# One decay product per diagonal block of a bidirectional state-space scan: step sizes moved into the exponents

## The chip, the cores and the metric

The kernel runs on one core of one Trainium2 chip, in one launch. The metric is the device time of that core in microseconds. TensorE (PE, its weight loads PEld), VectorE (DVE), ScalarE (ACT), GpSimd (POOL) and SyncE (SP) run their own instruction lists in order and meet at semaphores.

## The reference, cut to what matters

An encoder of two layers over 256 tokens of width 1024. Each layer has a differential attention beside a bidirectional Mamba-2 scan, then a PEER mixture that gathers expert rows. The change touches the scan alone:

```python
def ssd_scan(x, dt, a_neg, bm, cm):
    ...
    xs = (x.astype(jnp.float32) * dt[..., None]).reshape(b, c, q, g, r, p)
    a = (dt * a_neg).reshape(b, c, q, g, r).transpose(0, 3, 4, 1, 2)
    ...
    a_cs = jnp.cumsum(a, axis=-1)
    decay_in = jnp.exp(segsum(a))
    cb = jnp.einsum('bclgn,bcsgn->bgcls', cc, bc)
    y_diag = jnp.einsum('bgrcls,bcsgrp->bclgrp', cb[:, :, None] * decay_in, xs)
    ...
```

It runs once forward and once on the reversed sequence, and the results are added: `y = y_fwd + y_bwd + d_skip * x`. There are 32 heads in 8 groups of 4 (one B and one C per group), and the sequence is two blocks of 128 tokens. `y_off`, the part that crosses from one block to the other, is in this kernel a further 128 x 128 block of the same kind.

## The kernel before, in words

Everything is fp32 and the order of every engine is written out by hand. In the stage of the scan, TensorE makes the z projection in ten half chunks (`beside`, and two ahead of it; line 424, 16 matmuls each) and between them works on the groups: `c_times_b(g)` (line 545) makes the 256 x 256 products of C and B in bank 4, and line 581 multiplies the finished decay blocks of group g with x.

For one group, `m_mat` holds six blocks of 128 x 128 for each of the four heads, in two buffers by the parity of g: t = 0, 1 are the forward diagonal blocks of the two token blocks, t = 2, 3 the backward ones, t = 4, 5 the two cross blocks (forward 0 to 1, backward 1 to 0). They come about as follows.

- GpSimd loads the rows of the cumulative sums, broadcast to all partitions, into `fbuf` (line 1470, one load for each group and direction, three buffers).
- VectorE, in `differences(g, ts)` (line 1183), subtracts the column `f_col` and cuts at zero, one tensor_scalar for each head; ScalarE, in `block_exps` (line 827), takes the exponential of a whole t. The cross blocks are exponentials of `fbuf` with a bias, made by ScalarE alone (`cross_exps`, line 839).
- VectorE, in `decay_times_cb(g)`, masks the diagonal products of C and B out of PSUM with the triangles (lines 1190, 1191, `cbm`), multiplies t = 0 to 3 with them (line 1196), and last the cross blocks (line 1199) with the part of `cbm` that ScalarE copies in `cross_cb(g)` (line 847). The last product signals `m_ready`, for which TensorE waits ahead of line 581.
- The triangles zero the other half of a diagonal block. Two sets of x stand by, `x_fwd` and `x_bwd`, each x times the step sizes of its direction (line 1165, out of the transposes in banks 4 to 7). Each y block is the sum of three products: forward diagonal, backward diagonal, and a cross block.

ScalarE also does the Silu of the z tiles (`aside`, line 821; the last four are sigmoids, line 800), which needs another activation table than the exponential, so that two table loads of 1.28 us lie around it. Its order for group g+1 is: cross_exps t = 4, block_exps t = 0, 1, aside, cross_exps t = 5, block_exps t = 2, 3, cross_cb, square of group g-1 (line 860). VectorE's order in turn g of its loop is: differences(g+1) t = 0, 1; `skip_and_gate(g-1)` (lines 1206, 1211: skip term, product with z); differences(g+1) t = 2, 3; decay_times_cb(g+1); `scaled(g-2)` (line 1216, z times the norm's gain). GpSimd adds the squares up (line 1457).

Of the kernel before, what the change touches and what calls it, by code (L numbers as in the profile page):

```python
# [51 lines left out]
PARTS = [(0, 0, 1), (0, 1, 1), (0, 2, 2), (0, 4, 2), (0, 6, 2), (1, 0, 2), (1, 2, 2), (1, 4, 2), (1, 6, 2)]  # L52

# [71 lines left out]
def encoder_kernel(nc, x, positions, consts, params, w_stream, w_dt, keys_t, norm2_rows, final_row,  # L125
                   peer_uv, out):
    with ExitStack() as ctx:
# [54 lines left out]
        x_fwd, _ = place(at - 2 * HEADS * SEQ * 4, "x_fwd", [P, TB, INNER])  # L182
        attT, _ = place(at, "attT", [P, KD, SEQ])
        x_bwd, _ = place(at, "x_bwd", [P, TB, INNER])
# [6 lines left out]
        cbm, at = place(at, "cbm", [P, 2, 6, P])  # L191
# [89 lines left out]
        cums_done = sem("cums_done", 1)  # L281
        cums_copied = sem("cums_copied", 1)
# [27 lines left out]
        cboff_copied = sem("cboff_copied", GROUPS)  # L310
        cb_masked = sem("cb_masked", GROUPS)
# [65 lines left out]
        def _(pe):  # L377
# [5 lines left out]
            for L in range(DEPTH):  # L383
# [156 lines left out]
                def c_times_b(g):  # L540
                    if g > 0:
                        wait(cb_masked, g, L)
                        wait(cboff_copied, g, L)
# [20 lines left out]
                for g in range(GROUPS):  # L564
# [7 lines left out]
                    for l in range(TB):  # L572

                        terms = [(0, 0, x_fwd), (2, 0, x_bwd), (5, 1, x_bwd)] if l == 0 else \
                                [(1, 1, x_fwd), (3, 1, x_bwd), (4, 0, x_fwd)]
                        for j in range(2):
                            for n, (t, s, xs) in enumerate(terms):
                                for u in range(2):
                                    r = 2 * j + u
                                    h = HPG * g + r  # L580
                                    ins = pe.matmul(two(5 + p)[u * SP_:(u + 1) * SP_, j, l * P:(l + 1) * P],  # L581
                                                    xs[:, s, h * SP_:(h + 1) * SP_], m_mat[:, p, t, r, :],
                                                    start=(n == 0), stop=(n == 2))
# [122 lines left out]
        def _(act):  # L706
# [21 lines left out]
            for L in range(DEPTH):  # L728
# [52 lines left out]
                for h in range(HEADS):  # L781
                    p = h % 2
                    if h + 1 < HEADS:
                        exps(h + 1)
                    if h >= 1:
# [37 lines left out]
                def block_exps(g, ts):  # L823

                    for t in ts:
                        wait(diff_ready, 4 * g + t + 1, L)
                        act.activation(m_mat[:, g % 2, t], m_mat[:, g % 2, t], ACT.Exp).then_inc(dec_exp.sem, 1)

                def cross_exps(g, t):
# [8 lines left out]
                    for r in range(HPG):  # L838
                        ins = act.activation(m_mat[:, g % 2, t, r, :], fbuf[:, slot, r, b, :], ACT.Exp,  # L839
# [3 lines left out]
                def cross_cb(g):  # L843
                    wait(cb_masked, g + 1, L)
                    if g >= 2:
                        act.wait_ge(m_ready.sem, m_ready.at(L, g - 1))
                    act.activation(cbm[:, g % 2, 4:6, :], bank[4][:, P:3 * P].rearrange("p (t l) -> p t l", t=2), ACT.Copy)\
                        .then_inc(cboff_copied.sem, 1)
# [124 lines left out]
        def _(dve):  # L973
# [38 lines left out]
            for L in range(DEPTH):  # L1012
# [116 lines left out]
                for h in range(HEADS):  # L1129
# [3 lines left out]
                    if h + 1 < HEADS:  # L1133
# [15 lines left out]
                step(dve.tensor_copy(f_col[:].rearrange("p b n -> p (b n)"), bank[3][:, 0:128]))  # L1149
                dve.tensor_tensor(off_b[:, 0:SH], bank[3][:, 128:128 + SH], f_col[:, 0, 0:SH], ALU.subtract)  # L1150
                dve.tensor_tensor(off_b[:, SH:2 * SH], bank[3][:, 192 + SH:192 + 2 * SH], f_col[:, 1, SH:2 * SH],
                                  ALU.subtract).then_inc(cums_copied.sem, 1)

# [17 lines left out]
                blocks = bank[4][:].rearrange("p (a l) -> p a l", l=P)  # L1171

                def differences(g, ts):
# [3 lines left out]
                    for t in ts:  # L1177
# [402 lines left out]
```

## Time and profile before

| what | value |
|---|---|
| median of 3 runs | 2359.17 us (2358.14 to 2359.28) |
| the profiled execution | 2360.61 us, its span 2357.8 us |
| TensorE busy over the span | 2055.4 us (87%) |
| VectorE busy | 1347.5 us (57%) |
| ScalarE busy | 758.7 us (32%) |
| GpSimd busy | 565.6 us (24%) |
| mean granted TensorE clock | 0.987 |

The span runs from the first to the last instruction. Busy shares are means over stages that differ: the scan lies at 301.9 to 418.3 us in the first layer and at 1476.9 to 1593.2 us in the second, and the gathering of the experts takes most of the rest.

### The profile page before, as it was taken

Reading aid. Unit: us, or ns where it says so; the run is one execution under the profiler, and the core shown is the slowest. Engines: PE = TensorE matmul, PEld = TensorE weight load, DVE = VectorE, ACT = ScalarE, POOL = GpSimd, SP = SyncE. Lnnn points to the kernel's source line nnn. Section 1 sums busy time; section 2 is a strip of 40 time slices with the busy share of each in tenths; the row PEclk is TensorE's granted clock in tenths of the full one; section 3 lists DMA queues with packets and bytes.
Section 4 is the critical chain, followed back from the end, with each engine's and each line's share of the span. In section 5 each row is a group of like instructions: output and inputs, shape, how many; then the busy total and the mean of one; then the engine's idle time right before and its main releaser. Section 6 shows DMA issues by size and latency. Waiting matters only on the chain.

```text
span 2357.8 us, 23073 instructions
## 1 busy us (share of the span) xinstructions
PE 2055.4 (87%) x8224; PEld 1312.6 (56%) x8224; DVE 1347.5 (57%) x3260; ACT 758.7 (32%) x2029; POOL 565.6 (24%) x598
## 2 busy tenths in 40 slices
PE   7999999999888787777789999999998888777775
PEld 6688888864444332222276888888644444322222
DVE  2367268148765576574423762781486765766644
ACT  2143257023333233323221432560233333233232
POOL 1000002014333333333210000020143333343331
PEclk9999999999999999999989999999999999999999
DMA  5423444559999999999723334445699999999996
GB/s 192 147 108 143 171 168 163 205 230 421 421 423 420 421 422 421 421 421 422 329 81 143 122 129 171 170 161 205 258 422 421 421 422 421 422 421 421 422 421 258
DMA packets 91426, 706.28 MB, mean 300 GB/s; under 512 B 10769, under 2 KB 10897, under 8 KB 16817
## 3 DMA queue, kind: packets, MB, share of 16 engines
q0 software_dynamic: 79424, 554.87, 57.1%
q1 hardware_dynamic: 11168, 146.29, 16.2%
q10 hardware_dynamic: 720, 3.67, 0.5%
q8 instruction: 64, 1.05, 0.2%
q14 instruction: 50, 0.40, 0.0%
HBM read 702.56 MB, written 1.18 MB: 298 GB/s over the span
## 4 chain that ended last, share of the span: by engine, by line
PE 53%; DMA 32%; DVE 7%; ACT 3%; issue 2%; POOL 2%; DVEq 0%; POOLq 0%; SPq 0%; ACTq 0%
DMA ring<-in_peer_uv,ex_i 31%; PE bank L424 23%; PE bank L693 10%; PE bank L409 7%; DVE ring L1379 5%; PE bank L634 3%; PE bank L600 2%; PE bank L445 2%; POOL ring L1489 2%; PE bank L581 2%; ACT diag L934 1%; ACT wgt L927 1%; PE bank L493 1%; PE bank L545 1%; PE bank L467 1%
## 5 line engine op out<-in xcount | busy, mean ns | idle before, releaser
L693 PE MATMUL bank<-ring,diag 128*128 128x512 f32 x2048 | 952.2, 609 | 253.2 <-ACT diag L934 252.7
L1379 DVE SCALAR_TENSOR_TENSOR ring<-ring,h 128x1024 f32<-128x1024 f32 x512 | 607.1, 1223 | 460.9 <-DMA ring<-in_peer_uv,ex_i 457.1
L693 PEld LDWEIGHTS bank<-ring,diag 128*128 128x128 f32 x2048 | 373.8, 192 | 795.8 <-ACT diag L934 416.5
L1489 POOL DMA_INDIRECT ring<-in_peer_uv,ex_i x512 | 501.8, 980 | 975.9 <-PE bank L693 680.0
L424 PE MATMUL bank<-hT,w_ring 128*128 128x256 f32 x2560 | 570.2, 383 | 1.9 <-ACT hT L724 1.9
L424 PEld LDWEIGHTS bank<-hT,w_ring 128*128 128x128 f32 x2560 | 485.4, 191 | 74.7 <-issue 7.4
L921 ACT ACTIVATE gel<-act_u 128x2 f32<-128x2 f32 x256 | 52.1, 203 | 862.2 <-DVE ring L1379 861.9
L934 ACT ACTIVATE diag<-cst,wgt 128x128 f32<-128x128 f32 x512 | 177.5, 394 | 8.4
L927 ACT ACTIVATE wgt<-gel,gate_w 128x1 f32<-128x1 f32 x512 | 123.0, 287 | 9.5
L1101 DVE SCALAR_TENSOR_TENSOR c_tmp<-xbc,par_all,c_tmp 128x254 f32<-128x254 f32 (+1 forms) x256 | 112.4, 480 | 4.5
L409 PE MATMUL bank<-zT,w_ring 128*128 128x256 f32 x512 | 111.0, 379 | 0.2
L409 PEld LDWEIGHTS bank<-zT,w_ring 128*128 128x128 f32 x512 | 97.1, 190 | 14.1 <-issue 1.0
L1449 POOL DMA_DIRECT2D cs_rows_dram<-cs_rows x2 | 1.1, 572 | 388.6 <-DVE cs_rows L1146 388.6
L1051 DVE TENSOR_TENSOR rot_tmp<-partner,sin_t 128x512 f32<-128x512 f32 x16 | 11.1, 692 | 108.2 <-DMA partner<-qk 107.0
L634 PEld LDWEIGHTS bank<-hT,w_ring 128*128 128x128 f32 x512 | 61.3, 192 | 12.4 <-issue 12.4
L1470 POOL DMA_DIRECT2D fbuf<-cs_rows_dram x32 | 17.2, 538 | 205.0 <-ACT m_mat L839 155.6
L634 PEld LDWEIGHTS bank<-hT,wq 128*128 128x128 f32 x512 | 60.1, 192 | 10.1 <-issue 10.1
L713 ACT ACTIVATE xn<-x_tok 128x1024 f32<-128x1024 f32 x10 | 10.5, 1051 | 165.5 <-DVE x_tok L1256 151.2
L634 PE MATMUL bank<-hT,wq 128*128 128x128 f32 x512 | 61.0, 275 | 0.6 <-issue 0.6
L634 PE MATMUL bank<-hT,w_ring 128*128 128x128 f32 x512 | 61.4, 275 | 0.0
L1099 DVE TENSOR_SCALAR c_tmp<-xbc,par_all 128x256 f32<-128x256 f32 x64 | 23.4, 408 | 65.2 <-ACT xbc L773 65.2
L409 PE MATMUL bank<-attT,w_ring 128*128 128x256 f32 x256 | 55.8, 380 | 2.4 <-ACT attT L811 2.4
(196 smaller groups left out, 1703.8 us busy)
## 6 DMA issues: line engine op xcount, KB each, us to landing
w_ring<-in_w_stream SPq DMA_DIRECT2D x62, 2048.0 KB
fbuf<-cs_rows_dram POOLq DMA_DIRECT2D x32, 512.0 KB, 5.0
wq<-in_w_stream SPq DMA_DIRECT2D x4, 2048.0 KB, 10.1
ring<-in_peer_uv,ex_i POOLq DMA_INDIRECT x512
out<-in_w_stream SPq DMA_DIRECT2D x2, 2048.0 KB, 12.8
keys<-in_keys_t ACTq DMA_DIRECT2D x2, 1024.0 KB, 4.9
x_tok<-in_x SPq DMA_DIRECT2D x1, 1024.0 KB, 4.9
partner<-qk POOLq DMA_DIRECT2D x32, 32.0 KB, 7.0
```

The lines of the kernel that those rows point to most:

```text
L409: ins = pe.matmul(two(b0 + j // 2)[:, j % 2, :], w[:, k, j * P:(j + 1) * P], rhs(k), start=(k == 0), stop=(k == ks - 1))
L424: ins = pe.matmul(two(m % 2)[:, j % 2, :], w[:, k, j * P:(j + 1) * P], hT[:, k, :], start=(k == 0), stop=(k == KD - 1))
L445: ins = pe.matmul(bank[m % 2][:], hT[:, k, b * P:(b + 1) * P], w[:, k, :], start=(k == 0), stop=(k == KD - 1))
L581: ins = pe.matmul(two(5 + p)[u * SP_:(u + 1) * SP_, j, l * P:(l + 1) * P], xs[:, s, h * SP_:(h + 1) * SP_], m_mat[:, p, t, r, :], start=(n ...
L634: ins = pe.matmul(to[:, j * P:(j + 1) * P], w[:, k, col:col + P], hT[:, k, b * P:(b + 1) * P], start=(k == 0), stop=(k == KD - 1))
L693: ins = pe.matmul(bank[b0 + n][:], diag[:, PAIR * (m % 2) + s, :], ring[:, slot, DM + n * 512:DM + (n + 1) * 512], start=False, stop=True, ...
L921: act.activation(gel[:, b, j:j + PAIR], act_u[:, b, j:j + PAIR], ACT.Gelu).then_inc(gelu_done.sem, 1)
L927: ins = act.activation(wgt[:, b, j + s:j + s + 1], gel[:, b, j + s:j + s + 1], ACT.Copy, scale=gates[:, j + s:j + s + 1])
L934: ins = act.activation(diag[:, PAIR * (m % 2) + s, :], ident, ACT.Copy, scale=wgt[:, b, j + s:j + s + 1])
L1101: ins = dve.scalar_tensor_tensor(out=dst, in0=src, scalar=w, in1=dst, op0=ALU.mult, op1=ALU.add)
L1379: ins = dve.scalar_tensor_tensor(out=row, in0=row, scalar=1.0, in1=h2[:, b, :], op0=ALU.mult, op1=ALU.mult, accum_out=act_u[:, b, PAIR * k ...
L1489: pool.indirect_dma_start(ring[:, PAIR * q + s, :], None, peer_uv, bass.IndirectOffsetOnAxis(ap=ex_i[:, b, j:j + 1], axis=0))\
```

## The change

The product of the decays and the step size, exp(difference) x dt, becomes exp(difference + log dt), so that both directions can use the same x without a factor and their two diagonal blocks can be added ahead of one common product with C times B. In steps:

- ScalarE takes the logarithm of the step sizes once a layer, and VectorE subtracts it in `f_col`. `off_b`, the bias of the cross blocks, is made from `f_col` and so holds it too.
- The triangles become a term of the exponent: `low` is 0 where the triangle is 1 and -1e30 elsewhere. `differences` adds it, in a scalar_tensor_tensor with two tensor inputs in place of the tensor_scalar; the cut at zero goes.
- The slots of `m_mat` are renumbered (`DIAG`): forward diagonal in 0 and 3, cross blocks in 1 and 2, backward diagonal in 4 and 5. VectorE multiplies slots 1, 2, adds 4, 5 to 0, 3, and multiplies 0, 3.
- ScalarE's `cross_cb` copies all four blocks of C times B, 512 wide, and is the only one that reads them from PSUM.
- There are two y products for each block instead of three, and one copy of x, `x_tm`, without a factor.

```diff
+DIAG = (0, 3, 4, 5)
...
                 def c_times_b(g):
                     if g > 0:
-                        wait(cb_masked, g, L)
-                        wait(cboff_copied, g, L)
+                        wait(cb_copied, g, L)
...
-                        terms = [(0, 0, x_fwd), (2, 0, x_bwd), (5, 1, x_bwd)] if l == 0 else \
-                                [(1, 1, x_fwd), (3, 1, x_bwd), (4, 0, x_fwd)]
+                        terms = [(0, 0), (2, 1)] if l == 0 else [(3, 1), (1, 0)]
...
+                    if h == 0:
+                        wait(a_ready, 1, L)
+                        act.activation(sp[:, 2, :], dt_v[:].rearrange("p b n -> p (b n)"), ACT.Ln).then_inc(dt_log.sem, 1)
...
                 def cross_cb(g):
-                    wait(cb_masked, g + 1, L)
+                    wait(cb_done, g + 1, L)
                     if g >= 2:
                         act.wait_ge(m_ready.sem, m_ready.at(L, g - 1))
-                    act.activation(cbm[:, g % 2, 4:6, :], bank[4][:, P:3 * P].rearrange("p (t l) -> p t l", t=2), ACT.Copy)\
-                        .then_inc(cboff_copied.sem, 1)
+                    act.activation(cbm[:, g % 2], bank[4][:].rearrange("p (t l) -> p t l", t=4), ACT.Copy)\
+                        .then_inc(cb_copied.sem, 1)
...
-                step(dve.tensor_copy(f_col[:].rearrange("p b n -> p (b n)"), bank[3][:, 0:128]))
+                wait(dt_log, 1, L)
+                step(dve.tensor_tensor(f_col[:].rearrange("p b n -> p (b n)"), bank[3][:, 0:128], sp[:, 2, :], ALU.subtract))
...
+                step(dve.tensor_scalar(low[:], cst[:, CONST["tri_le"][0]:CONST["tri_ge"][1]], -1.0, 1.0e30, ALU.add, ALU.mult))
...
-                    for d, xs in enumerate((x_fwd, x_bwd)):
-                        ins = dve.tensor_tensor(xs[:, b, c * 512:(c + 1) * 512].rearrange("p (h n) -> p h n", n=SP_),
-                                                bank[4 + i % 4][:].rearrange("p (h n) -> p h n", n=SP_),
-                                                bc(dt_v[:, b, d * SH + 8 * c:d * SH + 8 * c + 8], 2, SP_), ALU.mult)
+                    ins = dve.tensor_copy(x_tm[:, b, c * 512:(c + 1) * 512], bank[4 + i % 4][:])
...
-                            ins = dve.tensor_scalar(m_mat[:, p, t, r, :], fbuf[:, slot, r, b, :],
-                                                    f_col[:, b, col:col + 1], 0.0, ALU.subtract, ALU.min)
+                            ins = dve.scalar_tensor_tensor(out=m_mat[:, p, DIAG[t], r, :], in0=fbuf[:, slot, r, b, :],
+                                                           scalar=f_col[:, b, col:col + 1], in1=low[:, d * P:(d + 1) * P],
+                                                           op0=ALU.subtract, op1=ALU.add)
...
                 def decay_times_cb(g):
                     p = g % 2
-                    wait(cb_done, g + 1, L)
-                    dve.tensor_tensor(cbm[:, p, 0:2, :], blocks[:, 0:4:3, :], bc(tri_le, 1, 2), ALU.mult)
-                    dve.tensor_tensor(cbm[:, p, 2:4, :], blocks[:, 0:4:3, :], bc(tri_ge, 1, 2), ALU.mult)\
-                        .then_inc(cb_masked.sem, 1)
-                    wait(cb_masked, g + 1, L)
-                    for t in range(4):
-                        wait(dec_exp, 4 * g + t + 1, L)
-                        dve.tensor_tensor(m_mat[:, p, t], m_mat[:, p, t], bc(cbm[:, p, t, :], 1, HPG), ALU.mult)
+                    diag_m = m_mat[:, p, 0:4:3]
+                    wait(cb_copied, g + 1, L)
                     wait(offexp_done, 2 * g + 2, L)
-                    wait(cboff_copied, g + 1, L)
-                    dve.tensor_tensor(m_mat[:, p, 4:6], m_mat[:, p, 4:6], bc(cbm[:, p, 4:6, :], 2, HPG), ALU.mult)\
+                    dve.tensor_tensor(m_mat[:, p, 1:3], m_mat[:, p, 1:3], bc(cbm[:, p, 1:3, :], 2, HPG), ALU.mult)
+                    wait(dec_exp, 4 * g + 4, L)
+                    step(dve.tensor_tensor(diag_m, diag_m, m_mat[:, p, 4:6], ALU.add))
+                    dve.tensor_tensor(diag_m, diag_m, bc(cbm[:, p, 0:4:3, :], 2, HPG), ALU.mult)\
                         .then_inc(m_ready.sem, 1)
```

On VectorE, in the third group of a layer, from the differences of t = 3 to the signal `m_ready`, before (the names in brackets are the semaphores that a row waits for; `dec_exp` is an exponential of ScalarE, `cb_done` TensorE's C times B, `cboff_copied` ScalarE's copy):

```order
L1183 TENSOR_SCALAR m_mat<-fbuf,f_col 128x128 [waits f_loaded2]
L1183 TENSOR_SCALAR m_mat<-fbuf,f_col 128x128 x3
L1190 TENSOR_TENSOR cbm<-bank,cst 128x256 [waits cb_done]
L1191 TENSOR_TENSOR cbm<-bank,cst 128x256
L1196 TENSOR_TENSOR m_mat<-m_mat,cbm 128x512 [waits dec_exp,cb_masked]
L1196 TENSOR_TENSOR m_mat<-m_mat,cbm 128x512 [waits dec_exp] x3
L1199 TENSOR_TENSOR m_mat<-m_mat,cbm 128x1024 [waits cboff_copied,offexp_done]
```

Seven kinds of work lie there, and only the last row waits for ScalarE's copy. After the change the same place reads:

```order
L1185 SCALAR_TENSOR_TENSOR m_mat<-fbuf,f_col,low 128x128 [waits f_loaded2]
L1185 SCALAR_TENSOR_TENSOR m_mat<-fbuf,f_col,low 128x128 x3
L1195 TENSOR_TENSOR m_mat<-m_mat,cbm 128x1024 [waits offexp_done,cb_copied]
L1197 TENSOR_TENSOR m_mat<-m_mat 128x2x512 [waits dec_exp]
L1198 TENSOR_TENSOR m_mat<-m_mat,cbm 128x2x512 [waits dve_step]
```

The two masked copies and the four products by t are gone; the wait for the copy, now `cb_copied`, has moved from the last row to the first, ahead of all three operations.

On ScalarE, in the same group, from the table load behind the Silu to the copy of C times B, before:

```order
L839 ACT_TABLE_LOAD
L839 ACTIVATE m_mat<-fbuf,off_b 128x128 [waits f_loaded2]
L839 ACTIVATE m_mat<-fbuf,off_b 128x128 x3
L827 ACTIVATE m_mat<-m_mat 128x512 [waits diff_ready] x2
L847 ACTIVATE cbm<-bank 128x256 [waits m_ready,cb_masked]
```

and after the change:

```order
L843 ACT_TABLE_LOAD
L843 ACTIVATE m_mat<-fbuf,off_b 128x128 [waits f_loaded2]
L843 ACTIVATE m_mat<-fbuf,off_b 128x128 x3
L831 ACTIVATE m_mat<-m_mat 128x512 [waits diff_ready] x2
L851 ACTIVATE cbm<-bank 128x512 [waits m_ready,cb_done]
```

The place of the copy behind the exponentials of t = 2 and 3 is the same; it is twice as wide, and waits for TensorE's product itself instead of VectorE's masking.

## Rows read from the trace of the kernel before

**Rows 1.** Chain that ended last, layer 0: start us, us, what.

```profile
333.23 2.77 PE bank L581 x48
336.00 7.11 PE bank L424 x32
343.11 0.86 PE bank L545 x4
...
407.54 2.77 PE bank L581 x48
```

**Rows 2.** Stretches, both layers: us, busy us (instructions) by engine, granted clock, DMA.

```profile
301.90:418.30 116.40, 116.38 (x823) 101.52 (x820) 92.26 (x239) 75.27 (x146) 17.76 (x20) 1.00 0.46 168
1476.90:1593.20 116.30, 116.22 (x821) 101.36 (x819) 92.15 (x240) 75.32 (x147) 17.73 (x20) 1.00 0.46 168
```

**Rows 3.** Timeline, ScalarE: start us, us, instructions [idle before <-releaser].

```profile
350.92 0.63 ACT L827 ACTIVATE m_mat<-m_mat 128x512 f32<-128x512 f32 x1 [0.15 <-DVE m_mat L1183]
351.56 1.28 ACT L821 ACT_TABLE_LOAD   x1
353.88 0.60 ACT L821 ACTIVATE zT<-bank 128x512 f32<-128x512 f32 x1 [1.04 <-PE bank L424]
...
355.79 1.28 ACT L839 ACTIVATE m_mat<-fbuf,off_b 128x128 f32<-128x128 f32 x4
356.98 1.14 ACT L827 ACTIVATE m_mat<-m_mat 128x512 f32<-128x512 f32 x2
358.02 0.36 ACT L847 ACTIVATE cbm<-bank 128x256 f32<-128x256 f32 x1
...
364.62 0.60 ACT L821 ACTIVATE zT<-bank 128x512 f32<-128x512 f32 x1 [0.51 <-PE bank L424]
```

**Rows 4.** Timeline, VectorE, the same stretch.

```profile
349.23 1.65 DVE L1183 TENSOR_SCALAR m_mat<-fbuf,f_col 128x128 f32<-128x128 f32 x8
350.80 0.86 DVE L1206 SCALAR_TENSOR_TENSOR xbc<-xbc,par_all,bank 128x256 f32<-128x256 f32 x2
351.70 0.69 DVE L1211 TENSOR_TENSOR zT<-zT,xbc 128x512 f32<-128x512 f32 x1
...
357.62 1.29 DVE L1196 TENSOR_TENSOR m_mat<-m_mat,cbm 128x512 f32<-128x512 f32 x2 [0.80 <-ACT m_mat L827]
358.83 1.22 DVE L1199 TENSOR_TENSOR m_mat<-m_mat,cbm 128x1024 f32<-128x1024 f32 x1
359.97 0.61 DVE L1216 TENSOR_SCALAR zT<-zT,par_all 128x256 f32<-128x256 f32 x2
360.49 1.65 DVE L1183 TENSOR_SCALAR m_mat<-fbuf,f_col 128x128 f32<-128x128 f32 x8
```

**Rows 5.** Groups by line and shape: busy us, mean ns, idle before.

```profile
L1183 DVE TENSOR_SCALAR m_mat<-fbuf,f_col 128x128 f32<-128x128 f32 x256 | 52.6, 278 | 1.7 <-DMA fbuf<-cs_rows_dram 1.7
...
L1117 DVE SCALAR_TENSOR_TENSOR e_buf<-e_buf,rec 128x256 f32<-128x256 f32 x32 | 14.1, 481 | 0.6
...
L791 ACT ACTIVATE wT<-bank 128x512 f32<-128x512 f32 x16 | 9.5, 591 | 0.0
```

**Rows 6.** Timeline, ScalarE, the first group's copy.

```profile
324.07 0.35 ACT L847 ACTIVATE cbm<-bank 128x256 f32<-128x256 f32 x1
```

**Rows 7.** Timeline, GpSimd and VectorE, layer 0, sixth group.

```profile
391.43 2.20 POOL L1457 TENSOR_TENSOR xbc<-xbc 128x512 f32<-128x512 f32 x1 [5.69 <-ACT xbc L860]
...
392.43 1.62 DVE L1216 TENSOR_SCALAR zT<-zT,par_all 128x256 f32<-128x256 f32 x2
```

**Rows 8.** TensorE's timeline around a wait and without one, and that stretch's granted clock.

```profile
714.29 5.63 PE L693 MATMUL bank<-ring,diag 128*128 128x512 f32 x8 [6.17 <-ACT diag L934]
...
981.70 3.60 PE L693 MATMUL bank<-ring,diag 128*128 128x512 f32 x8
...
712.00:721.90 9.90, 7.61 (x25) 4.40 (x26) 6.81 (x13) 2.75 (x10) 1.40 (x2) 0.69 1.01 420
```

**Rows 9.** Timelines of ScalarE and VectorE at two earlier waits.

```profile
125.44 0.60 ACT L773 ACTIVATE xbc<-bank 128x512 f32<-128x512 f32 x1 [6.71 <-PE bank L424]
...
279.77 0.69 DVE L1158 TENSOR_TENSOR gateT<-bank,gateT 128x512 f32<-128x512 f32 x1 [9.40 <-PE bank L409]
```

More of the change, by code:

```diff
@@ L181, in encoder_kernel @@
         qk, at = place(at, "qk", [P, 2 * HEADS, SEQ])
-        x_fwd, _ = place(at - 2 * HEADS * SEQ * 4, "x_fwd", [P, TB, INNER])
+        x_tm, _ = place(at - 2 * HEADS * SEQ * 4, "x_tm", [P, TB, INNER])
         attT, _ = place(at, "attT", [P, KD, SEQ])
-        x_bwd, _ = place(at, "x_bwd", [P, TB, INNER])
+        low, _ = place(at + KD * SEQ * 4, "low", [P, 2 * P])
         v_tok, at = place(at + KD * SEQ * 4, "v_tok", [P, TB, DM])
@@ L190, in encoder_kernel @@
         m_mat, at = place(at, "m_mat", [P, 2, 6, HPG, P])
-        cbm, at = place(at, "cbm", [P, 2, 6, P])
+        cbm, at = place(at, "cbm", [P, 2, 4, P])
         fbuf, at = place(at, "fbuf", [P, 3, HPG, TB, P])
@@ L281, in encoder_kernel @@
         cums_done = sem("cums_done", 1)
+        dt_log = sem("dt_log", 1)
         cums_copied = sem("cums_copied", 1)
@@ L309, in encoder_kernel @@
         offexp_done = sem("offexp_done", 2 * GROUPS)
-        cboff_copied = sem("cboff_copied", GROUPS)
-        cb_masked = sem("cb_masked", GROUPS)
+        cb_copied = sem("cb_copied", GROUPS)
         dec_exp = sem("dec_exp", 4 * GROUPS)
@@ L572, in _ @@
                     for l in range(TB):
-                        terms = [(0, 0, x_fwd), (2, 0, x_bwd), (5, 1, x_bwd)] if l == 0 else \
-                                [(1, 1, x_fwd), (3, 1, x_bwd), (4, 0, x_fwd)]
+                        terms = [(0, 0), (2, 1)] if l == 0 else [(3, 1), (1, 0)]
                         for j in range(2):
-                            for n, (t, s, xs) in enumerate(terms):
+                            for n, (t, s) in enumerate(terms):
                                 for u in range(2):
@@ L581, in _ @@
                                     ins = pe.matmul(two(5 + p)[u * SP_:(u + 1) * SP_, j, l * P:(l + 1) * P],
-                                                    xs[:, s, h * SP_:(h + 1) * SP_], m_mat[:, p, t, r, :],
-                                                    start=(n == 0), stop=(n == 2))
+                                                    x_tm[:, s, h * SP_:(h + 1) * SP_], m_mat[:, p, t, r, :],
+                                                    start=(n == 0), stop=(n == 1))
                     ins.then_inc(y_done.sem, 1)
@@ L826, in block_exps @@
                         wait(diff_ready, 4 * g + t + 1, L)
-                        act.activation(m_mat[:, g % 2, t], m_mat[:, g % 2, t], ACT.Exp).then_inc(dec_exp.sem, 1)
+                        act.activation(m_mat[:, g % 2, DIAG[t]], m_mat[:, g % 2, DIAG[t]], ACT.Exp).then_inc(dec_exp.sem, 1)
                 def cross_exps(g, t):
@@ L838, in cross_exps @@
                     for r in range(HPG):
-                        ins = act.activation(m_mat[:, g % 2, t, r, :], fbuf[:, slot, r, b, :], ACT.Exp,
+                        ins = act.activation(m_mat[:, g % 2, t - 3, r, :], fbuf[:, slot, r, b, :], ACT.Exp,
                                              bias=off_b[:, col + r:col + r + 1])
@@ L1163, in _ @@
                     wait(xt_full, i + 1, L)
-                    for d, xs in enumerate((x_fwd, x_bwd)):
-                        ins = dve.tensor_tensor(xs[:, b, c * 512:(c + 1) * 512].rearrange("p (h n) -> p h n", n=SP_),
-                                                bank[4 + i % 4][:].rearrange("p (h n) -> p h n", n=SP_),
-                                                bc(dt_v[:, b, d * SH + 8 * c:d * SH + 8 * c + 8], 2, SP_), ALU.mult)
+                    ins = dve.tensor_copy(x_tm[:, b, c * 512:(c + 1) * 512], bank[4 + i % 4][:])
                     ins.then_inc(xt_empty.sem, 1)
-                blocks = bank[4][:].rearrange("p (a l) -> p a l", l=P)
                 def differences(g, ts):
@@ L1491, in _ @@
                                 .then_inc(gathered[q], 16)
-DVE_STEPS = 280
+DVE_STEPS = 289
 def _columns(w, parts):
```

## The prediction

> **What bounds the kernel now.** The chain that ended last was read first, in the stage where the change sits (the state-space part of a layer, 301.9 to 418.3 us in layer 0). It is TensorE without a break: per group of heads 2.77 us of y product, 7.11 us of the z projection beside it and 0.86 us of C times B, together 10.74 us [rows 1]. The table of stretches says the same of both layers: TensorE is busy 116.38 of 116.40 us and 116.22 of 116.30, at full granted clock, VectorE 92 and ScalarE 75 us [rows 2]. From busy shares one would conclude that only TensorE matters. So the timelines of the two other engines were read next, for one group. On ScalarE, in front of the Silu at 353.88, there is 1.04 us of waiting for TensorE, and 0.51 us one group later [rows 3]. VectorE waits 0.80 us for ScalarE's exponentials, then works almost without a gap [rows 4]. The reader is to see that these two hand work back and forth in a loop that is only half a microsecond shorter than TensorE's 10.74.
>
> That loop, for group g+1, starts when VectorE has ended the differences t = 0, 1. ScalarE then does the exponential of t = 1, a table load, the Silu of a z tile, a table load, four cross exponentials and arrives at the exponential of t = 2: 350.92 to 356.98 less the 1.04 us of waiting, 5.02 us [rows 3]. To the end of t = 3's it is 1.15 more (0.52 to the next start, 0.63). VectorE multiplies t = 3 (0.60) and the cross blocks (1.14, from 358.83 to 359.97), scales two z tiles (0.52) and does eight differences (1.57, and 0.12 until ScalarE starts on them) [rows 4]: 5.02 + 1.15 + 0.60 + 1.14 + 0.52 + 1.69 = 10.12 us. TensorE's 10.74 less 10.12 is 0.62; the waiting of 0.51 agrees.
>
> **The change part by part.** *TensorE.* 24 y products of a group become 16: 2.77 x 16/24 = 1.85, so 0.92 us less of 10.74 [rows 1], and over 16 groups 14.8 us if nothing else came to bind.
>
> *VectorE, differences.* A tensor_scalar on 128 elements takes 278 ns, and starts 196 ns after the one before it (1.57/8). It becomes a scalar_tensor_tensor that reads a second tensor. No row has this one at 128 elements with a scalar from memory. The nearest has 256 of them in 481 ns [rows 5]; a product of 1024 starts the next after 1.14 us and one of 512 after 0.605 [rows 4], 1.04 ns per element, so 128 less are 133 ns less: 348 ns, and with the same overlap of 0.08 us a start every 0.267. Below lies the present 0.196, above the full 0.348 without overlap. Eight of them take 2.14 instead of 1.57 us. The Trainium skill (VectorE: DVE Perf Modes, "The perf-mode tier table") says that a one-source tensor_scalar on fp32 in SBUF runs at twice the rate and that a tensor_tensor, whose second operand takes the other port, does not; the rows bear it out. Its formula for fp32 tensor_tensor, (N + 151)/0.96, gives an estimate of 291 ns here, and the sum would be some 5 us less by it.
>
> *VectorE, the product.* Two masked copies out of PSUM and four products of 512 (4 x 0.605 = 2.4 us) go. What is left is one product of the cross blocks, one sum and one product of the diagonal blocks, each as the 1024-element row: 1.14, 1.26 (it waits for its own end: 1.22 + 0.04) and 1.14 [rows 4]. VectorE's own work per group hardly changes: 0.52 for z, twice 2.14, 0.90 and 0.61 for the gating (350.80 to 351.70, and 0.69 less the overlap of 0.08) and 3.54, 9.85.
>
> *The wait.* This is the term that decides. Before, VectorE multiplied t = 0, 1, 2 while ScalarE was still at its exponentials, and only the cross product had to follow ScalarE's copy of C times B. Now all three operations stand behind that copy, and on ScalarE the copy stands behind the exponentials of t = 2, 3. The copy is 512 wide from PSUM, 0.59 us as the copy of that shape [rows 5], instead of 0.36. Queued behind the waiting VectorE are the scaling of z, the next differences and the gating of the group before; ScalarE waits for the differences. The loop becomes 5.02 (to t = 2) + 1.04 (to the copy's start) + 0.62 (copy and hand-over) + 1.14 + 1.26 + 1.14 + 0.52 + 2.14 + 0.12 = 13.00 us. TensorE needs 9.82. So it waits 3.2 us per group for its blocks.
>
> *From where on.* In layer 0 the first copy starts at 324.07, as now, since ScalarE gets its Silu input from TensorE [rows 6]; +0.62 + 3.6 makes the blocks of group 0 ready at 328.3, before TensorE's y product at 333.23. Group 1: TensorE ends its projection at 333.23 - 0.86 = 332.37, Silu right behind it at 332.4, t = 2 another 3.10 later at 335.5, blocks at 335.5 + 1.04 + 0.62 + 3.62 = 340.8; TensorE comes at 333.23 + 9.82 = 343.05. Group 2: differences end at 342.9, blocks at 342.9 + 5.02 + 5.28 = 353.2; TensorE comes at 352.87 and waits. Then group 3 after 12.5 us (no z to scale yet), groups 4 to 7 after 13.0 each: 365.7, 378.7, 391.7, 404.7, 417.7. The last y product starts at 417.7 instead of 407.54 and is 0.92 shorter: 9.2 us per layer.
>
> *GpSimd.* Its sum of squares holds VectorE's SBUF work up: at 391.43 it took 2.20 us, and the scaling next on VectorE 1.62 instead of 0.61 [rows 7]. Now ScalarE's square, which releases it, comes right behind the copy, so that the sums of groups 4 and 5 fall into the three operations of groups 6 and 7. Nothing to 2 x 1.3 us; I take 1.3 per layer.
>
> *The clock.* In front of the last y product TensorE will stand still for about 5 us (404.7 + 1.85 + 7.11 = 413.7, to 417.7 and the 1.3). After a wait of 6.17 us the granted clock was 0.69 over the stretch around it, between the levels of 1.2 and 2.4 GHz, and eight matmuls took 5.63 us against 3.60 [rows 8]: 2.0 us, which nothing hides behind the last group. Between groups the same loss hides in the 3.2 us wait. I take 2.0 per layer; nothing if the clock holds. The Trainium skill (TensorE: Matmul & The Clock Gate, Part 1) has the same rule, that an idle array falls to half its clock.
>
> *At nothing.* The logarithm of the step sizes and one more table load (1.3 + 0.3 us on ScalarE, once a layer) lie in front of a wait of 6.71 us for TensorE; the mask `low` and the subtraction lie in VectorE's 9.40 us of waiting for the attention projection [rows 9]. Without that cover each would cost its own 0.3 to 1.6 us. Eight fewer scaled copies of x take 8 x 0.605 = 4.8 us off VectorE ahead of the first differences, and give back nothing, since the first copy above is tied to TensorE.
>
> Sum per layer: 9.2 + 1.3 + 2.0 = 12.5; two layers 25. The profiled execution took 2360.61 us (span 2357.8), 1.4 above the median of 2359.17; both layers have the same stage, and the difference is added to the median: 2384.
>
> **The rivals.** (a) TensorE stays the bound, 9.82 us a group: 14.8 us off, 2344. For it speak the unbroken chain and that VectorE's own 9.85 us would nearly fit. Against it stands the loop, which would have to lose 3.2 of 13.0 us. It decides from the point where a group's blocks are ready within 9.82 us of those before. 5 in 100. (b) ScalarE's loads and Silu get out of the loop, and only VectorE's work and its gap for an exponential and the copy (1.26) remain: 11.1 us a group. Five groups from 352.9 on end at 408.4, 0.9 later than now, and the last product is 0.92 shorter: no change, 2359. For it speaks ScalarE's waiting in front of each Silu; against, that its instructions run in order and that the waits that now separate them fall away as soon as TensorE is early. 5 in 100. (c) TensorE at the lower level all through the waits: twice 9.82 is 19.6 us a group, five groups of 6.6 more: 33 us per layer, 66 in both, 2450. In rows 8 the clock came back within one stretch. 3 in 100. This is also what the page named above would make of a group if the array never counted as busy between the waits.
>
> **How the numbers follow.** The forecast holds 87 in 100. Its own ends: differences at 0.196 (eight save 0.57 us in six groups, 3.4 per layer), no loss to GpSimd or clock: 5.8 per layer, 2370.8; differences at 0.348 (0.65 per group, 3.9 more), GpSimd 2.6, clock 2.0: 17.7 per layer, 2394.6. The range 2368 to 2397 takes these ends, some 2.5 us wider on either side, and leaves out (a), (b) and (c). Runs of this kernel differ by 0.05%; 0.2%, 4.7 us, is about what can be told from no change. Faster 0.05, same 0.06, slower 0.89.
>
> **What would show it.** Right: in the changed profile TensorE waits for VectorE's last product in groups 2 to 7, two to five us each; VectorE waits about 3 us for ScalarE's copy; groups follow at 13 us; the y products take 1.85. Wrong: TensorE's chain unbroken in this stage, VectorE's first product starting ahead of the exponentials of t = 2 and 3, scalar_tensor_tensor at the old pace, or another stage that moves by more than 2 us.

## The result and the profile after

| what | before | changed |
|---|---|---|
| median of 4 runs, us | 2359.23 (2358.14 to 2360.20) | 2385.28 (2383.41 to 2387.72) |
| profiled execution, its span, us | 2360.61, 2357.8 | 2385.57, 2383.8 |
| TensorE, VectorE busy, us | 2055.4, 1347.5 | 2052.4, 1342.4 |

The changed kernel is slower: the ratio is 1.0115, with an interval of 1.0103 to 1.0127. Both of the engines from which the change takes work are busy for less time, and the kernel takes 26 us more. (TensorE's y products are some 14 us shorter at full clock, but behind the waits shown next its matmuls run slower, which takes most of that back: 3.0 us less remain.) The 26 us are waits, and the timeline of TensorE in layer 0 shows where (start us, us, instructions, idle time before and who ended it); it answers to [rows 1]:

```profile
332.58 1.97 PE L582 MATMUL bank<-m_mat,x_tm 128*64 128x128 f32 x32
...
352.67 1.97 PE L582 MATMUL bank<-m_mat,x_tm 128*64 128x128 f32 x32 [0.29 <-DVE m_mat L1198]
354.57 7.17 PE L427 MATMUL bank<-hT,w_ring 128*128 128x256 f32 x32
361.58 1.03 PE L547 MATMUL bank<-xbc 128*128 128x256 f32 x4
365.11 3.57 PE L582 MATMUL bank<-m_mat,x_tm 128*64 128x128 f32 x32 [2.50 <-DVE m_mat L1198]
...
378.07 1.97 PE L582 MATMUL bank<-m_mat,x_tm 128*64 128x128 f32 x32 [1.42 <-DVE m_mat L1198]
...
391.02 2.49 PE L582 MATMUL bank<-m_mat,x_tm 128*64 128x128 f32 x32 [2.52 <-DVE m_mat L1198]
...
405.30 3.08 PE L582 MATMUL bank<-m_mat,x_tm 128*64 128x128 f32 x32 [2.70 <-DVE m_mat L1198]
...
419.57 3.63 PE L582 MATMUL bank<-m_mat,x_tm 128*64 128x128 f32 x32 [3.57 <-DVE m_mat L1198]
423.13 7.17 PE L427 MATMUL bank<-hT,w_ring 128*128 128x256 f32 x32
```

The chain that was unbroken has a wait for VectorE's last product (L1198) in front of each y product from the third on. The y products follow one another at 12.96 us (365.11, 378.07, 391.02), then at 14.28 (391.02, 405.30, 419.57), where the three rows of a group in [rows 1] add up to 10.74. Layer 1 repeats it: waits of 0.29, 2.50, 1.56, 2.52, 2.71 and 3.58 us.

The chain that ended last, over one turn of that loop (start us, us, what):

```profile
361.43 1.22 DVE m_mat L1195
362.66 1.15 DVE m_mat L1197
363.87 1.10 issue
...
365.58 2.11 DVE m_mat L1185 x8
367.71 0.63 ACT m_mat L831
368.36 1.28 ACT L825
369.65 0.60 ACT zT L825
370.27 1.28 ACT L843
371.56 1.05 ACT m_mat L843 x4
372.75 1.13 ACT m_mat L831 x2
373.88 0.49 ACT cbm L851
374.39 1.23 DVE m_mat L1195
```

TensorE is not in it. From one cross product (361.43) to the next (374.39) the chain goes through VectorE's three operations, the scaling of z (left out here), its differences, an exponential, a table load, the Silu, a table load, the cross exponentials, two exponentials and the copy, without any idle time. The "issue" row is the last product, L1198, which runs from 363.83 to 365.06. The Silu (369.65) no longer waits for TensorE, as it did in [rows 3]. In the last two groups two sigmoids stand in the Silu's place, 0.84 us instead of 0.60 (the same chain, further on):

```profile
395.57 0.84 ACT gateT L804 x2
```

VectorE in the same stretch, against [rows 4], and later where GpSimd comes in:

```profile
343.71 2.19 DVE L1185 SCALAR_TENSOR_TENSOR m_mat<-fbuf,f_col,low 128x128 f32<-128x128 f32 x8
349.00 1.23 DVE L1195 TENSOR_TENSOR m_mat<-m_mat,cbm 128x1024 f32<-128x1024 f32 x1 [3.10 <-ACT cbm L851]
...
374.39 1.23 DVE L1195 TENSOR_TENSOR m_mat<-m_mat,cbm 128x1024 f32<-128x1024 f32 x1 [1.84 <-ACT cbm L851]
375.54 1.22 DVE L1197 TENSOR_TENSOR m_mat<-m_mat 128x1024 f32<-128x1024 f32 x1
...
394.41 1.86 DVE L1210 TENSOR_TENSOR zT<-zT,xbc 128x512 f32<-128x512 f32 x1
...
401.69 2.29 DVE L1197 TENSOR_TENSOR m_mat<-m_mat 128x1024 f32<-128x1024 f32 x1
...
415.97 2.28 DVE L1197 TENSOR_TENSOR m_mat<-m_mat 128x1024 f32<-128x1024 f32 x1
```

VectorE stands idle for 3.1 us ahead of the copy, and for 1.84 us at 374.39. Its sum L1197 takes 1.22 us, and 2.29 and 2.28 in the last two groups, where GpSimd adds squares at the same time (against [rows 7]):

```profile
394.44 1.28 POOL L1456 TENSOR_TENSOR xbc<-xbc 128x512 f32<-128x512 f32 x1
401.12 1.78 POOL L1456 TENSOR_TENSOR xbc<-xbc 128x512 f32<-128x512 f32 x1 [5.40 <-ACT xbc L864]
415.39 1.78 POOL L1456 TENSOR_TENSOR xbc<-xbc 128x512 f32<-128x512 f32 x1 [12.49 <-ACT xbc L864]
```

GpSimd's 401.12 ends at 402.90, and the sum on VectorE, which takes 1.22 alone, ends 1.08 us after that, at 403.98. The 1.07 us that the sum takes longer and the 0.25 of the sigmoids are what the pace of 14.28 has above 12.96. GpSimd's earlier sums hold VectorE up too (394.41, the product with z, takes 1.86 instead of 0.69), but that eats only into VectorE's wait for the copy and costs nothing here.

The groups by line and shape, against [rows 5] (busy us, mean ns, idle time before):

```profile
L1185 DVE SCALAR_TENSOR_TENSOR m_mat<-fbuf,f_col,low 128x128 f32<-128x128 f32 x256 | 69.5, 343 | 0.0
L582 PE MATMUL bank<-m_mat,x_tm 128*64 128x128 f32 x512 | 41.5, 330 | 26.2 <-DVE m_mat L1198 26.2
L1195 DVE TENSOR_TENSOR m_mat<-m_mat,cbm 128x1024 f32<-128x1024 f32 x16 | 19.6, 1225 | 57.4 <-ACT cbm L851 57.4
```

And stretches, against [rows 2] and [rows 8]: the whole stage in layer 0, then the y products at 365.11, 378.07 and 419.57 with the waits ahead of them (us, busy us of PE, PEld, DVE, ACT, POOL, granted clock, DMA):

```profile
301.90:430.00 128.10, 114.86 (x687) 98.76 (x686) 88.81 (x198) 76.46 (x144) 16.88 (x20) 0.95 0.41 152
362.60:368.70 6.10, 3.60 (x34) 3.38 (x33) 6.03 (x16) 2.09 (x5) 0.62 (x2) 0.72 0.36 144
375.60:380.00 4.40, 2.98 (x38) 2.33 (x36) 4.37 (x11) 0.83 (x3) 0.00 (x0) 1.00 0.18 62
416.00:423.20 7.20, 3.63 (x33) 3.33 (x33) 6.00 (x10) 2.08 (x4) 2.08 (x2) 0.76 0.02 7
```

After waits of 2.50 and 3.57 us the granted clock was 0.72 and 0.76 over the stretch and 32 matmuls took 3.57 and 3.63 us; after 1.42 us it stayed at 1.00, and they took 1.97.

### The profile page after: what moved, and what is told of

It reads as the page before. It is cut to its first block, busy times and chain, and to the rows that moved or that the text cites. A ratio compares the mean times of both kernels' runs of the same rounds, so it can differ in the third digit from the quotient of the medians.

```text
span 2383.8 us, 22459 instructions
## 1 busy us (share of the span) xinstructions
PE 2052.4 (86%) x7968; PEld 1307.8 (55%) x7968; DVE 1342.4 (56%) x3182; ACT 765.4 (32%) x2033; POOL 565.0 (24%) x598
## 4 chain that ended last, share of the span: by engine, by line
PE 45%; DMA 32%; DVE 10%; ACT 7%; issue 3%; POOL 2%; POOLq 0%; DVEq 0%; SPq 0%; ACTq 0%
DMA ring<-in_peer_uv,ex_i 32%; PE bank L427 19%; PE bank L694 9%; PE bank L412 7%; DVE ring L1378 5%; PE bank L635 2%; PE bank L601 2%; PE bank L448 2%; POOL ring L1488 2%; ACT diag L938 1%; DVE m_mat L1185 1%; ACT m_mat L831 1%; DVE m_mat L1197 1%; ACT L843 1%; DVE m_mat L1195 1%
## 5 line engine op out<-in xcount | busy, mean ns | idle before, releaser
L1185 DVE SCALAR_TENSOR_TENSOR m_mat<-fbuf,f_col,low 128x128 f32<-128x128 f32 x256 | 69.5, 343 | 0.0
L582 PE MATMUL bank<-m_mat,x_tm 128*64 128x128 f32 x512 | 41.5, 330 | 26.2 <-DVE m_mat L1198 26.2
L714 ACT ACTIVATE xn<-x_tok 128x1024 f32<-128x1024 f32 x10 | 10.5, 1052 | 165.8 <-DVE x_tok L1255 151.2
```

The lines of the kernel that those rows point to most:

```text
L1185: ins = dve.scalar_tensor_tensor(out=m_mat[:, p, DIAG[t], r, :], in0=fbuf[:, slot, r, b, :], scalar=f_col[:, b, col:col + 1], in1=low[:, d ...
```

## The experiments

The theory: the loop between VectorE and ScalarE is the bound, because all of VectorE's work with C times B stands behind ScalarE's copy and that behind a Silu with two table loads. The main rivals: the two-input differences are the cost by themselves; the slower clock is; or TensorE's saving is worth nothing in this stage anyway. Each kernel is timed against the kernel before on its own chip; "waits" are TensorE's waits in front of the y products, both layers together.

| kernel | median us | ratio, interval | waits us |
|---|---|---|---|
| changed, repeated | 2385.46 | 1.0116, 1.0099 to 1.0133 | 26.2 |
| copy early | 2369.75 | 1.0049, 1.0032 to 1.0066 | 16.0 |
| sum first | 2377.42 | 1.0078, 1.0062 to 1.0095 | 19.9 |
| one-input differences | 2377.35 | 1.0080, 1.0063 to 1.0097 | 24.1 |
| Silu ahead | 2352.38 | 0.9971, 0.9959 to 0.9984 | 7.0 |
| Silu ahead, no sums | 2343.44 | 0.9936, 0.9919 to 0.9952 | none |
| Silu ahead, sums on VectorE | 2345.12 | 0.9941, 0.9925 to 0.9958 | none |
| before, Silu ahead | 2358.11 | 0.9996, 0.9986 to 1.0005 | none |
| before, two products | 2344.80 | 0.9944, 0.9927 to 0.9960 | 1.2 |
| wait filled with 10 | 2386.02 | 1.0114, 1.0097 to 1.0131 | 0.6 |
| wait filled with 5 | 2384.92 | 1.0115, 1.0098 to 1.0132 | 11.7 |
| filled with 5, last with 10 | 2381.56 | 1.0099, 1.0082 to 1.0116 | 7.4 |

**Copy early.** ScalarE copies C times B right behind the Silu. Nothing else moves.

```diff
                     aside(M_Z + 3 + g)
                     if g + 1 < GROUPS:
+                        cross_cb(g + 1)
                         cross_exps(g + 1, 5)
                         block_exps(g + 1, (2, 3))
-                        cross_cb(g + 1)
```

> ScalarE's copy of C times B is moved from behind the exponentials of t = 2, 3 to the place right behind the z tile's Silu; nothing else changes. Theory (the loop from VectorE's differences over ScalarE's exponentials and copy back to VectorE's three operations sets the pace): VectorE multiplies the cross blocks while ScalarE is at the exponentials, so 1.15 us of the 12.96 leave the loop; some of the lead lasts longer too; the last y product comes 7 to 8 us earlier per layer, 2366 to 2370 us. Rival, VectorE's own work is the bound (9.85 us plus GpSimd's collisions): it does the same work, 2385. Rival, the falls of TensorE's clock are the loss: at most 4 falls of 1.7 us per layer come back, and only where a wait gets short; above 2372.

It took 2369.75 us: 15.5 of the lost 26 come back from the place of one instruction, and the pace falls to 12.0 us a group (372.48 to 384.47). On VectorE the cross product now waits for ScalarE's cross exponentials (L843) instead of the copy, and from the third group on for 0.9 to 2.4 us instead of 1.8 to 3.4:

```profile
380.80 1.23 DVE L1195 TENSOR_TENSOR m_mat<-m_mat,cbm 128x1024 f32<-128x1024 f32 x1 [0.97 <-ACT m_mat L843]
```

**Sum first.** The copy stays late; VectorE does the sum, which needs no C times B, ahead of the wait for it.

```diff
+                    wait(dec_exp, 4 * g + 4, L)
+                    st.do(dve.tensor_tensor(diag_m, diag_m, m_mat[:, p, 4:6], ALU.add))
                     wait(cb_copied, g + 1, L)
...
-                    wait(dec_exp, 4 * g + 4, L)
-                    step(dve.tensor_tensor(diag_m, diag_m, m_mat[:, p, 4:6], ALU.add))
+                    st.wait()
```

> VectorE adds the backward diagonal blocks to the forward ones first, ahead of its wait for ScalarE's copy, and multiplies the cross blocks behind it; the same operations. Theory of the loop: the sum runs beside the copy, 0.6 us of 12.96 go, and the sum no longer waits for its own end: 3 us per layer, 2379. Rival, VectorE's work: 2385. Rival, the clock: 2385, since every wait stays above 1 us.

2377.42 us. The pace fell to 12.35 us (374.94 to 387.29), that is by 0.61: the copy (0.49 us on the chain) now lies beside the sum, and the last product no longer stands right behind the sum whose end it waits for (some 0.1). Both edits shorten the loop alone and leave TensorE's work as it is, and the time follows.

**One-input differences.** The differences go back to tensor_scalar, and `low` is not added, so that the triangles are missing from the exponents.

```diff
-                            ins = dve.scalar_tensor_tensor(out=m_mat[:, p, DIAG[t], r, :], in0=fbuf[:, slot, r, b, :],
-                                                           scalar=f_col[:, b, col:col + 1], in1=low[:, d * P:(d + 1) * P],
-                                                           op0=ALU.subtract, op1=ALU.add)
+                            ins = dve.tensor_scalar(m_mat[:, p, DIAG[t], r, :], fbuf[:, slot, r, b, :],
+                                                    f_col[:, b, col:col + 1], 0.0, ALU.subtract, ALU.min)
```

> The differences are again the tensor_scalar of the kernel before, with the cut at zero and without the mask in the exponent (the triangles are left out, so the diagonal blocks hold both halves). Theory of the loop: eight differences of each group lie in it, 8 x 0.066 = 0.53 us of 12.96; 3 us per layer, 2379, that is a quarter of the loss. Rival, the two-tensor operation on VectorE is what made the kernel slower: 16 x 0.066 = 1.06 us per group, all of it counts, 17 us back and the saving of TensorE on top, under 2365.

2377.35 us and a pace of 12.43 (374.26 to 386.69). The dearer differences cost 8 us of the 26; the rival that they are the whole cost falls.

**Silu ahead.** ScalarE does the Silu before any of the group's block exponentials, so that the two table loads run while VectorE makes the differences.

```diff
                     if g + 1 < GROUPS:
                         cross_exps(g + 1, 4)
-                        block_exps(g + 1, (0, 1))
                     aside(M_Z + 3 + g)
                     if g + 1 < GROUPS:
                         cross_exps(g + 1, 5)
-                        block_exps(g + 1, (2, 3))
                         cross_cb(g + 1)
+                        block_exps(g + 1, (0, 1))
+                        block_exps(g + 1, (2, 3))
```

> On ScalarE, the z tile's Silu with its two table loads, the second cross exponentials and the copy come ahead of all four exponentials of the differences, so that they fill ScalarE's wait for VectorE. Theory of the loop: what is left between VectorE's last difference and its sum is one exponential, the loop falls below TensorE's 9.82 us but for GpSimd's collisions, TensorE is the bound again and its saving shows: 2347 to 2349, faster than both kernels. Rival, VectorE's work with GpSimd's collisions (9.85 + 1.3): 11 us a group from the fourth on, 2360 to 2385. Rival, clock: not under 2372.

2352.38 us, 33 less than the changed kernel and 5.9 below the kernel before beside it. It missed the expected 2347 to 2349 by 4 us. VectorE, without idle time by now, is late in the last groups:

```profile
388.71 1.21 DVE L1195 TENSOR_TENSOR m_mat<-m_mat,cbm 128x1024 f32<-128x1024 f32 x1
389.84 1.21 DVE L1197 TENSOR_TENSOR m_mat<-m_mat 128x1024 f32<-128x1024 f32 x1
391.09 2.17 DVE L1198 TENSOR_TENSOR m_mat<-m_mat,cbm 128x1024 f32<-128x1024 f32 x1
393.18 0.60 DVE L1215 TENSOR_SCALAR zT<-zT,par_all 128x256 f32<-128x256 f32 x2
```

In a group it has 9.85 us of its own and loses about 1 to one of GpSimd's sums (here 2.17 instead of 1.22): 10.7 to 10.95 us, against TensorE's 9.86. The collisions that cost nothing in the changed kernel count here, since VectorE has no idle time left to take them. TensorE waits 1.91 and 1.64 us in front of the last two y products of a layer.

**Silu ahead, no sums.** The same, with GpSimd's sums of squares left out, so that the norm's sum holds a part of the squares only; TensorE's wait for them goes too. Shown in part.

```diff
-                    if d == 0 and g >= 6:
-                        add_squares(g - 5)
...
-                for g in range(3, GROUPS):
-                    add_squares(g)
```

> The order of ScalarE of e4_silu_ahead, and GpSimd's sums of the squares are left out (the norm is then made from the first two tiles alone). Theory: in e4 VectorE's own 9.85 us per group plus 1.27 us of waiting for GpSimd is what keeps groups 4 to 7 at 11 us; without the sums VectorE needs 9.85, TensorE 9.82, and the waits of TensorE for its blocks, 7.0 us in e4, nearly vanish: 2345 to 2347. Rival: VectorE's work alone holds e4 back: 2351 to 2353.

2343.44 us, another 9 less (1.6 below the expected 2345 to 2347), and no wait in front of a y product, where the run before had 7.0 us. The miss of the run before was GpSimd's.

**Silu ahead, sums on VectorE.** The whole computation: VectorE adds the squares itself (0.68 us each), and ScalarE scales z in its place. Shown in part.

```diff
+                def scaled_z(g):
+                    wait(ysq_ready, g + 1, L)
+                    for t in (2 * g, 2 * g + 1):
+                        ins = act.activation(zT[:, t, :], zT[:, t, :], ACT.Copy, scale=param("sng", t, 1))
+                    ins.then_inc(m_scaled.sem, 1)
...
-                    for t in (2 * g, 2 * g + 1):
-                        ins = dve.tensor_scalar(zT[:, t, :], zT[:, t, :], param("sng", t, 1), None, ALU.mult)
-                    ins.then_inc(m_scaled.sem, 1)
+                    if g > 1:
+                        dve.wait_ge(ysq_added.sem, ysq_added.at(L, g - 1))
+                    if g > 0:
+                        dve.tensor_tensor(xbc[:, 0:2, :], xbc[:, 0:2, :], xbc[:, 2 * g:2 * g + 2, :], ALU.add)\
+                            .then_inc(ysq_added.sem, 1)
```

> The order of e4, the sums of the squares on VectorE (0.6 us each) instead of GpSimd, and the scaling of z on ScalarE (some 0.75 us per group) instead of VectorE; the whole computation. Theory: VectorE 9.85 - 0.52 + 0.60 = 9.93 us without collisions, ScalarE about 9.4, TensorE 9.82: the groups follow at about 9.9 and the time is 2345 to 2348. Rival: the longer ScalarE list makes a new loop, 2350 to 2356.

2345.12 us, 13.9 below the kernel before beside it. TensorE's timeline is whole again, at 9.86 us a group:

```profile
372.15 1.97 PE L582 MATMUL bank<-m_mat,x_tm 128*64 128x128 f32 x32
374.05 7.17 PE L427 MATMUL bank<-hT,w_ring 128*128 128x256 f32 x32
381.06 1.03 PE L547 MATMUL bank<-xbc 128*128 128x256 f32 x4
382.01 1.97 PE L582 MATMUL bank<-m_mat,x_tm 128*64 128x128 f32 x32
```

**Before, Silu ahead.** The same order of ScalarE in the kernel before, to see whether that order is worth something without the change.

```diff
                         cross_exps(g + 1, 4)
-                        block_exps(g + 1, (0, 1))
                     aside(M_Z + 3 + g)
                     if g + 1 < GROUPS:
                         cross_exps(g + 1, 5)
+                        block_exps(g + 1, (0, 1))
                         block_exps(g + 1, (2, 3))
```

> The kernel before, with ScalarE's Silu and second cross exponentials ahead of the four exponentials of the differences as in e4; the copy stays last, since it waits for VectorE's masking. Theory: TensorE's 10.74 us is the bound there, a shorter loop buys nothing: within 2 us of before, 2358. Rival: the order alone is what made e4 fast: 2352.

2358.11 us, no difference. Before, TensorE was the bound, and the slack only moves: the Silu's wait for TensorE at 361.56 is 2.21 us, where [rows 3] has 0.51 to 1.04.

**Before, two products.** The kernel before with the third y product left out, so that TensorE saves what it saves in the change and nothing else does.

```diff
-                            for n, (t, s, xs) in enumerate(terms):
+                            for n, (t, s, xs) in enumerate(terms[:2]):
...
-                                                    start=(n == 0), stop=(n == 2))
+                                                    start=(n == 0), stop=(n == 1))
```

> The kernel before, in which TensorE leaves out the third of the three y products of each block (a cross or a diagonal block is missing from the sum); VectorE and ScalarE do all of their work as before. It is the change's saving on TensorE without its other parts. Theory: the old loop of 10.12 us plus GpSimd's collisions is longer than TensorE's 9.82, but starts five us ahead and uses this up over the eight groups: 12 to 15 us less, 2344 to 2347. Rival, TensorE's products are not what bounds the stage before: within 3 us of 2359.

2344.80 us, 13.7 below the kernel before beside it. TensorE's saving by itself is worth nearly what the sum of 0.92 us over 16 groups says, and the rival that it is worth nothing falls.

**Filled waits.** To see what the slower clock costs, needless products of 256 columns stand ahead of TensorE's wait, 10 of them, or 5, from the fourth group on; in the third kernel 5, and 10 in a layer's last group.

```diff
+                    if g >= 3:
+                        for _ in range(5 if g + 1 < GROUPS else 10):
+                            pe.matmul(two(7)[:, 0, :], xbc[:, XT + g, 0:P], xbc[:, XT + GROUPS + g, :], start=True, stop=True)
                     pe.wait_ge(m_ready.sem, m_ready.at(L, g + 1))
```

> The changed kernel; in groups 3 to 7 TensorE does ten needless products of 256 columns (2.2 us) into a bank that nobody reads, right ahead of its wait for the blocks. Theory: TensorE is idle there and its work is not on the path, so the groups keep their 12.96 us; the waits get shorter than 1.5 us and the clock doesn't fall, which gives back the 1.7 us of the last y product: 2381 to 2383. Rival, TensorE still counts: 5 x 2.2 us per layer more, 2407. Rival, the clock costs nothing on the path: 2385.

> As e7_filled_wait with five needless products instead of ten. A product of 256 columns took 0.44 us there, not 0.22, so that the ten made TensorE's own period 14.2 us and hid what was asked; five make it 9.82 + 2.2 = 12.0, under the loop's 12.96. Theory: the groups keep 12.96 us, the granted clock stays at its upper level in the stage, the last y product takes 1.97 instead of 3.5 us: 3 us less than the changed kernel in both layers, 2382. Rival, the clock costs nothing on the path: 2385. Rival, TensorE's work counts: 2396.

> As e9b_half_fill, but ten needless products (4.4 us) instead of five in front of the last group's y product, where TensorE still waited 3.04 us and the clock still fell. Theory: the blocks of the last group come at the same time, TensorE waits for them under 1 us, the last y product takes 1.97 instead of 3.5 us in both layers: 3 us less than e9b_half_fill and the changed kernel, 2382, in the profile a z product that ends 1.6 us sooner behind it in each layer. Rival, the fall costs nothing on the path: 2385.

Ten in every group tell nothing: such a product takes 0.44 us (the profile lists it as two instructions, x20 for ten), twice what was assumed, so that the fill of 4.4 us itself became the bound, at 14.18 us a group. With five the y products between the groups run at full clock, and the pace stays where it was:

```profile
375.77 1.97 PE L585 MATMUL bank<-m_mat,x_tm 128*64 128x128 f32 x32 [0.37 <-DVE m_mat L1201]
...
388.74 1.97 PE L585 MATMUL bank<-m_mat,x_tm 128*64 128x128 f32 x32 [0.36 <-DVE m_mat L1201]
...
417.28 3.47 PE L585 MATMUL bank<-m_mat,x_tm 128*64 128x128 f32 x32 [3.04 <-DVE m_mat L1201]
420.68 7.30 PE L427 MATMUL bank<-hT,w_ring 128*128 128x256 f32 x32
```

From 375.77 to 388.74 it is 12.97 us. Between groups the fall of the clock hides in a wait that VectorE ends; the expected 2382 was missed since the last wait was longer than five products and the last y product still took 3.47. With ten in the last group it took 1.97, and the time was 2381.56:

```profile
414.27 4.48 PE L573 MATMUL bank<-xbc 128*128 128x256 f32 x20
419.64 1.97 PE L585 MATMUL bank<-m_mat,x_tm 128*64 128x128 f32 x32 [0.88 <-DVE m_mat L1201]
421.53 7.17 PE L427 MATMUL bank<-hT,w_ring 128*128 128x256 f32 x32
```

The intervals of the ratios with 5 and with 5 and 10 overlap, so the rows have to tell. Executions differ in when they reach the stage, and so the time is counted from the layer's first y product: the last one starts 87.0 us after it in all three (419.64 here less 332.64; 417.28 less 330.28 with five; 419.57 less 332.58 in the changed kernel), and the projection behind it 88.89, 90.40 and 90.55 us after it. So the clock costs 1.5 to 1.7 us per layer, and only the last group pays it.

**The changed kernel again**, on the chip of the wait filled with 5 and of the two products.

> The changed kernel once more, on the same chip as the two above, so that three us between it and e9b_half_fill can be told: 2385, against 2382 there if the clock's fall counts on the path, and the same time if it doesn't.

2385.46 us: the same result.

## Why the prediction was right

The direction, the mechanism and the pace were as predicted, and no step failed. That 2384 came so close to 2385.28 is in part luck, since the sizes were off both ways. In the terms of the sum, per layer:

| term | predicted us | measured us |
|---|---|---|
| loop in place of TensorE | 9.2 | 9.6 |
| GpSimd's sums | 1.3 | 2.1 |
| clock at the last y product | 2.0 | 1.7 |
| sum | 12.5 | 13.4 |

The measured ones come from the two timelines of layer 0. The last y product starts at 419.57 instead of 407.54 [rows 1], though the first one started 0.58 us earlier (332.58, not 333.16, a lead that was already there at 269 us): 12.6 us. Of these 2.1 are the two sums L1197 (2.29 and 2.28 less 1.22 each), 10.5 the loop, which the shorter y product (1.90 at full clock instead of 2.77) brings to 9.6. The last product took 3.63 instead of 1.90, 1.7 more. Two layers make 26.8; with 0.8 us by which the rest of that execution was shorter (the lead of 0.58, and 0.2 between the layers), the spans differ by 26.0.

*The loop.* 13.00 us were predicted and 12.96 measured; the blocks of groups 2 to 5 were due at 353.2, 365.7, 378.7 and 391.7 and were ready at 352.6, 365.1, 378.0 and 391.0, early by 0.6 to 0.7, which is about the lead. That the loop still came out 0.4 us above its term is due to the sigmoids of the last two groups, 0.25 us longer each than the Silu that the working took for every group. Each of the three edits that shorten only the loop shortened the pace and the time, and without the loop's lengthening TensorE's saving came through (2344.80). *The differences.* 348 ns and a start every 0.267 us were taken; 343 ns and 0.2625 (2.10 for eight) were measured. The estimate of 291 ns by the Trainium skill's formula for an fp32 tensor_tensor (VectorE: DVE Perf Modes, "The TRN2 errata") was too low for this instruction, and the nearest row was the better guide. *At nothing.* The logarithm with its table load (1.28 and 0.31) left ScalarE still waiting 2.19 us for TensorE behind it, and the copies of x did not bring the first copy of C times B forward: 323.49, the lead of 0.58 ahead of [rows 6].

*GpSimd* was sized by a guess between 0 and 2.6; both collisions came, at 1.07 each, in the two groups that were named. On this the Trainium skill (SBUF — State Buffer, "Who interferes with whom") has that a VectorE instruction with two inputs in SBUF and a GpSimd one that reads SBUF exclude one another for a whole instruction; the rows above agree, 1.08 us of VectorE's sum lying behind the end of GpSimd's (401.12 to 402.90). *The clock.* The loss between groups was hidden, as predicted, and the filled waits show it. *The waits* of "two to five us each" were too high: 0.29 to 3.57. For group 2 the working itself gave 0.3 (353.2 against 352.87). In group 4 (1.42) TensorE came later to its wait than reckoned, since its y product of 365.11 took 3.57; in the last group (3.57 instead of about 5) the y product before, of 405.30, took 3.08. *Rival (b)*, ScalarE's loads and Silu out of the loop, was ruled out rightly for the order as it stands, and was then made by hand: it gave 2352.4 where the working had 2359.

## What to carry to other kernels

When the bounding engine is made faster, look for the loop of the other engines that was nearly as long, and add up what the same edit puts into it: here TensorE's work fell by 0.9 us a group and the loop grew by 2.9. A wait moved ahead of three operations puts all three into the loop, so an instruction that releases others (a copy out of PSUM) belongs as early in its engine's order as its input allows, and work that nobody waits for (a Silu with two table loads) into the time in which that engine would be idle. An order that changes nothing while another engine is the bound can be worth 33 us after the bound has moved, so it is judged together with the change, and not only before it.

## What the hardware showed that was not expected

The granted clock after a wait did not follow from the wait's length alone: with one-input differences a y product took 1.97 us behind a wait of 2.50, and the next one 3.33 behind one of 2.49; with the sum first, two waits of 1.92 us were followed by 1.97 and by 3.31. The granted clock over the first pair, each product with its wait, was 1.00 and 0.75. The first pair in TensorE's timeline:

```profile
374.26 1.97 PE L582 MATMUL bank<-m_mat,x_tm 128*64 128x128 f32 x32 [2.50 <-DVE m_mat L1197]
...
386.69 3.33 PE L582 MATMUL bank<-m_mat,x_tm 128*64 128x128 f32 x32 [2.49 <-DVE m_mat L1197]
```

What sets it here stays open. A table load of 1.28 us started 0.02 us behind the exponential and the Silu 0.01 behind it, so that a change of tables cost 1.3 us in this loop and no more.
